# Attention with the values stationary and the probabilities scaled ahead

### Which function is being tuned?

```python
s = jnp.concatenate([s_win.reshape(b_, h_, rows, GRID_W, n_win), s_ctx], axis=-1)
p = jax.nn.softmax(s, axis=-1).astype(v.dtype)
p_win = p[..., :n_win].reshape(b_, h_, rows, GRID_W, kr, GRID_W)
p_ctx = p[..., n_win:]
o = (jnp.einsum('bhrqkc,bhrkcd->bhrqd', p_win, v_band)
     + jnp.einsum('bhrqj,bhjd->bhrqd', p_ctx, v_ctx))
...
branch_a = _fourier_mix(f) @ w_fourier
branch_b = _merge_heads(o_na) @ w_na_out
return (jax.nn.sigmoid(g_a) * branch_a + jax.nn.sigmoid(g_b) * branch_b) @ w_out
```

### What does the change do?

The value product now has V as the stationary operand (64 columns) and the transposed probabilities as the moving one (128 columns), so its output has channels in partitions; the two heads of a step go to the lower and the upper 64 output rows of one PSUM region, which one copy evicts to `OT`. The reciprocal of the row sum can no longer be applied to the output's rows, so VectorE scales the probabilities before TensorE transposes them. The closing transposes and their four uses of PSUM go, and `Oh` and `Ol` are made from `OT` by one cast and one subtraction. The second weight tile of a phase is rounded in step 5 (was 6) and its low part made in step 5 (was 7); the six bias tiles are made in steps 1, 2, 3, 4, 6, 6 (were 1, 2, 3, 5, 6, 7).

```diff
-BIAS_STEP = {1: 0, 2: 1, 3: 2, 5: 3, 6: 4, 7: 5}
+BIAS_STEPS = {1: (0,), 2: (1,), 3: (2,), 4: (3,), 6: (4, 5)}
...
-        def head_out(i):
-            return psum[:, 4 + i % 2, 0:HD]
+        def head_out(n, e):
+            return psum[HD * e:HD * e + HD, 4 + n % 2, 0:P]
+
+        def heads_out(n):
+            return psum[:, 4 + n % 2, 0:P]
...
TensorE, attention
-                        for b in units(n - 2):
-                            h, j = UNIT[b]
-                            pe.wait_ge(s_ptc, C["ptc"].next())
-                            if b == 0:
-                                all_evacuated()
-                            if b >= 2:
-                                pe.wait_ge(s_of, C["of"].next())
-                            vt = VTILES[j] + (8,) if j < QB else (7,)
-                            for t, v in enumerate(vt):
-                                mm = pe.matmul(head_out(b), PT[:, b % 4, t * P:(t + 1) * P],
-                                               V[:, v, h * HD:(h + 1) * HD], start=(t == 0), stop=(t == len(vt) - 1))
-                            mm.then_inc(s_o, 1)
-                            C["o"].next()
+                        pe.wait_ge(s_ptc, C["ptc"].next(2))
+                        if n == 2:
+                            all_evacuated()
+                        if n >= 4:
+                            pe.wait_ge(s_of, C["of"].next())
+                        j = UNIT[2 * n - 4][1]
+                        vt = VTILES[j] + (8,) if j < QB else (7,)
+                        for t, v in enumerate(vt):
+                            for e, b in enumerate(units(n - 2)):
+                                h = UNIT[b][0]
+                                mm = pe.matmul(head_out(n, e), V[:, v, h * HD:(h + 1) * HD],
+                                               PT[:, b % 4, t * P:(t + 1) * P], start=(t == 0),
+                                               stop=(t == len(vt) - 1))
+                        mm.then_inc(s_o, 1)
+                        C["o"].next()
...
-                            pe.wait_ge(s_exp, C["exp"].next())
+                            pe.wait_ge(s_scl, C["scl"].next())
...
TensorE, mixing
-                for c in range(4):
-                    if c == 2:
-                        attention_stored()
-                    u = next_use()
-                    for j in range(T // P):
-                        mm = pe.transpose(bank(u, j // 4, (j % 4) * P, (j % 4 + 1) * P),
-                                          Otok[:, j, c * P:(c + 1) * P], ident[:, :])
-                    filled(mm)
+                attention_stored()
...
ScalarE, attention
-                    if n in (1, 6):
+                    if n in (1, 5):
                         round_tile()
...
VectorE, attention
+                    if 1 <= n <= STEPS:
+                        for b in units(n - 1):
+                            dve.wait_ge(s_exp, C["exp"].next())
+                            dve.reciprocal(stat[:, b % 8, 3:4], stat[:, b % 8, 2:3]).then_inc(s_dve, 1)
+                            C["dve"].next()
+                        for b in units(n - 1):
+                            dve.wait_ge(s_dve, C["dve"].at(1 - b % 2))
+                            w = width(b)
+                            mark(dve.tensor_scalar(pr[:, b % 4, 0:w], pr[:, b % 4, 0:w], stat[:, b % 8, 3:4], None,
+                                                   ALU.mult), "scl")
                     if n < STEPS:
...
                     if n >= 2:
-                        for b in units(n - 2):
-                            h, j = UNIT[b]
-                            dve.wait_ge(s_dve, recip_at[b])
-                            dve.wait_ge(s_o, C["o"].next())
-                            col = (4 * hh + h) * HD
-                            mark(dve.tensor_scalar(Otok[:, j, col:col + HD], head_out(b), stat[:, b % 8, 3:4], None,
-                                                   ALU.mult), "of")
-                    if n in (2, 7):
+                        h, j = UNIT[2 * n - 4]
+                        dve.wait_ge(s_o, C["o"].next())
+                        mark(dve.tensor_copy(OT[:, 2 * hh + h // 2, j * P:(j + 1) * P], heads_out(n)), "of")
+                    if n in (2, 5):
                         low_tile()
...
VectorE, mixing
-                for c in range(4):
-                    u = use_no[0]
-                    dve.wait_ge(s_full, C["full"].next())
-                    split_from(bank(u, 0, 0, LAT), Oh[:, c, 0:LAT], Ol[:, c, 0:LAT])
-                    free(split_from(bank(u, 1, 0, P), Oh[:, c, LAT:T], Ol[:, c, LAT:T]))
+                dve.wait_ge(s_of, C["of"].at())
+                split_from(OT[:, :, :], Oh[:, :, :], Ol[:, :, :])
```

More of the change, by code:

```diff
@@ L48 @@
 TILES = 92
-USES = 203
+USES = 199
 PIECES = 11
@@ L254, in build @@
         Fl = at("Fl", 62592, [P, 5, 256], F32R)
-        Otok = at("Otok", 67712, [P, T // P, NA])
+        OT = at("OT", 67712, [P, 4, T])
         y32 = at("y32", 77952, [P, 4, T])
@@ L307, in query @@
                 return qT[po:po + HD, hp, j * P:(j + 1) * P]
-            return Otok[po:po + HD, j, 256 + hp * P:256 + (hp + 1) * P]
+            return OT[po:po + HD, 2 + hp, j * P:(j + 1) * P]
         def width(i):
@@ L358, in build @@
         s_o = sem("head_output_ready")
+        s_scl = sem("probs_scaled")
         s_of = sem("head_output_stored")
@@ L399, in make @@
                 tile=s_wstart, use=s_free, full=s_full, func=s_func, h=s_h, mods=s_mods, u32=s_u32,
-                sum=s_sum, added=s_added, sqsum=s_sqsum, var=s_var, std=s_std, u=s_u, mean=s_mean, xc=s_xc, sq=s_sq, xn=s_xn, y=s_y, att=s_att, max=s_max,
+                sum=s_sum, added=s_added, sqsum=s_sqsum, var=s_var, std=s_std, u=s_u, mean=s_mean, xc=s_xc, sq=s_sq, xn=s_xn, y=s_y, att=s_att, max=s_max, scl=s_scl,
                 sc=s_sc, exp=s_exp, of=s_of, fill=s_fill, fev=s_fev, pt=s_pt, ptc=s_ptc, o=s_o, mix=s_mix, mrg=s_mrg,
@@ L469, in _ @@
         def _(pe):
-            C = make("tile use full h u mean sum sqsum var att sc max exp pt ptc o of fill fev mix mrg opsplit prod snap tlow".split(), u=0)
+            C = make("tile use full h u mean sum sqsum var att sc max scl pt ptc o of fill fev mix mrg opsplit prod snap tlow".split(), u=0)
             tile, use = C["tile"], C["use"]
@@ L1514, in attention @@
                             act.wait_ge(s_pt, C["pt"].next())
-                            if b >= 4:
+                            if b >= 4 and b % 2 == 0:
                                 act.wait_ge(s_o, C["o"].next())
@@ L1518, in attention @@
                             C["ptc"].next()
-                    if n in (1, 6):
+                    if n in (1, 5):
                         round_tile()
-                C["o"].next(4)
+                C["o"].next(2)
                 use_no[0] += -use_no[0] % 4
@@ L1582, in mixing @@
                 attention()
-                skip(4)
                 def gates(i):
@@ L1623, in _ @@
         def _(dve):
-            C = make("use full func h mods u32 u mean sum sq sqsum added std xc xn att kv max sc exp of fill fev pt o mix mrg ada dve whi ophi opsplit wsum prod snap late add hsum hhi tsum thi tlow".split())
+            C = make("use full func h mods u32 u mean sum sq sqsum added std xc xn att kv max sc exp scl of fill fev pt o mix mrg ada dve whi ophi opsplit wsum prod snap late add hsum hhi tsum thi tlow".split())
             use = C["use"]
@@ L2237, in attention @@
             def attention(hh):
-                recip_at, bias_at = {}, {}
+                bias_at = {}
                 for n in range(STEPS + 2):
+                    if 1 <= n <= STEPS:
[8 more added lines that the diff above has]
+                                                   ALU.mult), "scl")
                     if n < STEPS:
@@ L2256, in attention @@
                         store_piece(hh, n - 1)
[L2257 to L2265, removed]
+                    if n == 1:
+                        dve.wait_ge(s_att, C["att"].next(64 if hh == 0 else 32))
+                    for step in BIAS_STEPS.get(n, ()):
+                        p, kind = divmod(step, 3)
                         for h in (2 * p, 2 * p + 1):
                             g = G[:, h, :, BIAS_OFF[kind]:BIAS_OFF[kind] + WCOLS].rearrange("p r t -> p t r")
-                            slot = 2 * (BIAS_STEP[n] % 2) + h % 2
+                            slot = 2 * (step % 2) + h % 2
                             dve.tensor_tensor(bm[:, slot, 0:256].rearrange("p (t r) -> p t r", r=ROWS),
@@ L2271, in attention @@
                                               ALU.subtract).then_inc(s_dve, 1)
-                            bias_at[BIAS_STEP[n]] = C["dve"].next()
+                            bias_at[step] = C["dve"].next()
                     if n >= 2:
-                        for b in units(n - 2):
-                            h, j = UNIT[b]
-                            dve.wait_ge(s_dve, recip_at[b])
```

(17 more changed lines are left out.)

### What did one profiled run look like?

How to read it: one execution, slowest core, us unless ns; L and a number is a source line. 1 busy time by engine, 2 the same in 40 slices (tenths; PEclk the granted TensorE clock), 3 DMA queues, 4 the chain that set the end, 5 groups by cost and what they waited for, 6 DMA issues and landing times.

```text
span 2651.7 us, 46222 instructions
## 1 busy us (share of the span) xinstructions
PE 2619.6 (99%) x18014; PEld 2589.6 (98%) x18014; DVE 2066.4 (78%) x3929; ACT 1059.4 (40%) x1866; POOL 0.2 (0%) x4
## 2 busy tenths in 40 slices
PE   8999999999999999999999999999999999999998
PEld 8999999999999999999999999999999999999997
DVE  7787986867766888798688888777786568987877
ACT  5145253533222534525352534534332225253453
POOL 0000000000000000000000000000000000000000
PEclk9999999999999999999999999999999999999998
DMA  7433422312333132242223242222313322324321
GB/s 281 138 111 106 166 93 98 120 69 98 112 127 124 67 112 96 93 161 95 96 96 120 87 150 104 95 106 98 114 65 127 137 69 101 115 87 151 113 100 58
DMA packets 77804, 295.38 MB, mean 111 GB/s; under 512 B 25168, under 2 KB 31568, under 8 KB 54096
## 3 DMA queue, kind: packets, MB, share of 16 engines
q1 hardware_dynamic: 51552, 211.16, 22.4%
q10 hardware_dynamic: 26096, 82.16, 8.8%
HBM read 289.62 MB, written 6.82 MB: 112 GB/s over the span
## 4 chain that ended last, share of the span: by engine, by line
PE 93%; DVE 4%; DMA 1%; issue 1%; ACT 1%; SPq 0%; ACTq 0%; DVEq 0%
PE psum L799 10%; PE psum L804 10%; PE psum L803 10%; PE psum L539 5%; PE psum L542 5%; PE psum L541 5%; PE psum L588 4%; PE psum L587 4%; PE psum L584 4%; PE psum L1102 3%; PE psum L1105 3%; PE psum L1104 3%; PE psum L688 2%; PE psum L693 2%; PE psum L692 2%; PE psum L900 2%
## 5 line engine op out<-in xcount | busy, mean ns | idle before, releaser
L804 PE MATMUL psum<-Th,w_lo 128*128 128x320 f32 x1024 | 316.4, 309 | 0.0
L799 PE MATMUL psum<-Th,w_hi 128*128 128x320 f32 x1024 | 316.3, 309 | 0.0
L803 PE MATMUL psum<-Tl,w_hi 128*128 128x320 f32 x1024 | 316.1, 309 | 0.0
L1163 ACT ACTIVATE w_hi<-w_raw 128x2048 fp32r<-128x2048 f32 x96 | 183.5, 1911 | 273.4 <-DVE acc L1728 119.8
L539 PE MATMUL psum<-Hh,w_hi 128*128 128x320 f32 x896 | 277.2, 309 | 3.3 <-DVE Hl L2032 2.4
L542 PE MATMUL psum<-Hh,w_lo 128*128 128x320 f32 x896 | 276.7, 309 | 0.0
L541 PE MATMUL psum<-Hl,w_hi 128*128 128x320 f32 x896 | 276.6, 309 | 0.0
L1645 DVE TENSOR_TENSOR w_lo<-w_raw,w_hi 128x2048 fp32r<-128x2048 f32 x96 | 219.6, 2288 | 54.5 <-ACT w_hi L1163 53.5
L799 PE MATMUL psum<-Uh,w_hi 128*128 128x320 f32 x768 | 237.5, 309 | 0.0
L803 PE MATMUL psum<-Ul,w_hi 128*128 128x320 f32 x768 | 237.2, 309 | 0.0
L804 PE MATMUL psum<-Uh,w_lo 128*128 128x320 f32 x768 | 236.6, 308 | 0.0
(11 more groups left out here) (348 smaller groups left out, 7243.8 us busy)
## 6 DMA issues: line engine op xcount, KB each, us to landing
w_raw<-in_wstream SPq DMA_DIRECT2D x184, 1024.0 KB, 4.8
ada_w<-in_ada ACTq DMA_DIRECT2D x145, 512.0 KB, 3.4
first_w<-in_ada SPq DMA_DIRECT2D x9, 512.0 KB, 14.8
first_w<-in_ada_first SPq DMA_DIRECT2D x6, 512.0 KB, 8.8
gath<-in_rpb SPq DMA_DIRECT2D x128, 24.0 KB, 3.5
G<-gath ACTq DMA_DIRECT2D x4, 768.0 KB, 4.7
X<-in_xT SPq DMA_DIRECT2D x8, 320.0 KB, 15.3
yT<-X SPq DMA_DIRECT2D x8, 192.0 KB, 1.9
```

Of the source, the lines that this page charges most:

```text
L799: m1 = pe.matmul(out, hi[:, k, :], rh, start=(start and k == 0), stop=False, skip_group_check=not start)
L803: pe.matmul(out, hi[:, k, :], rl, start=False, stop=False, skip_group_check=not start)
L804: mm = pe.matmul(out, lo[:, k, :], rh, start=False, stop=(k == 3), skip_group_check=not start)
L1163: act.activation(hi, w_raw[:, r, :, :], ACT.Copy).then_inc(s_whi, 1)
```

### What were the times without the change?

| | |
|---|---|
| time, median of 3 runs | 2649.9 us (2649.89 to 2650.17) |
| the profiled execution's own time | 2653.52 us |
| its span | 2651.7 us |
| TensorE matmul busy | 2619.6 us (99%) |
| TensorE weight load busy | 2589.6 us (98%) |
| VectorE busy | 2066.4 us (78%) |
| ScalarE busy | 1059.4 us (40%) |
| chain that ended last | TensorE 93%, VectorE 4% |
| mean granted TensorE clock | 0.996 |

### What was expected?

TensorE was taken to bound the attention stretch, its value passes paced by loading 128 stationary columns. Gains of 15 us (value passes) and 4.6 us (output transposes), about 19 us, gave 2649.9 - 19 = 2631 us, range 2622 to 2642 us.

### What happened to the run time?

Change in run time: -0.26%.

The changed kernel takes 2644.8 us (median of 20 runs, 2643.6 to 2646.0) against 2651.7 us (2649.9 to 2653.5) before: ratio 0.9974, interval 0.9968 to 0.9981. That is 6.9 us faster, where 19 were forecast, and above the range.

A forecast was written before the change was run, and what follows sets the result against it.

The forecast's parts named there:

- A value pass gets faster: Attention's value passes: loading 64 columns and moving 128 takes 0.07 us a pass instead of 0.118, 5.1 us less a phase.
- those 20 us: Forecast gain of the faster value passes over four phases where TensorE is last; 15 us of it was kept.
- the turning: Twenty TensorE transposes of the outputs, 2.23 us per layer plus a 0.70 us wait; removal saves 2.3 us twice, 4.6 us.
- The sum: The forecast's total gain: 15 us from value passes plus 4.6 us from the outputs' transposes, about 19 us.
- half of the gain: Later attention steps, where VectorE runs without a gap: half kept in three or four steps, so 20 us falls to 15.
- Moving the low part to a longer step: Taking the low part from the short step gives back about 1 us a phase; step 6's two bias tiles take most again.
- The way to a slower kernel: TensorE waits about 0.7 us for scaling in each of 40 steps and loads get no faster: 2673 us; slower 0.04.
- its other half: Second condition of the forecast's slower case: 64 stationary columns load no faster in the value passes.

### Why was the prediction wrong?

The kernel came out at 2644.8 us, 6.9 us faster; 2631 us, in a range from 2622 to 2642, had been forecast. The direction was right, and so was the reason given for the gain; what the new work on VectorE costs was not. The cause of the shortfall is the scaling of the probabilities, which the change puts on VectorE ahead of TensorE's transposes: with the scaling left out the kernel took 2627.9 us, 16.9 us less, and with every instruction kept but two weight-tile subtractions of a phase moved from ahead of it to behind it, 2636.7 us, 8.1 us less. A phase's twelve steps are numbered from 0 to 11 below.

- **A value pass gets faster, 0.118 to 0.07 us, because the load of 128 stationary columns set its pace.** Right: 0.068 us (0.81 us for twelve). Over eight full steps of 0.58 us and two context steps of 0.12 that is 4.9 us of TensorE's work a phase. The row that the reason was read from, score passes with 128 moving columns, had 128 stationary columns as well: it ruled out the moving side as the limit, but that 64 stationary columns load faster was shown only by the changed kernel. The Trainium skill (page "TensorE: Matmul & The Clock Gate", section "LDWEIGHTS (loading the stationary operand)") gives a weight load in ns as the number of columns divided by 1.2, whatever the rows: an estimate of 1.28 us for twelve loads of 128 columns and 0.64 for twelve of 64. The busy time fell from 1.41 to 0.64 us, which agrees for 64 and is a tenth above it for 128.
- **15 of those 20 us reach the end, since VectorE idles 1.8 to 3.5 us in the middle steps.** This is the step that failed. A phase gained 0.9 us in layer 1's first phase and 0.7 us in its second apart from the turning (3.2 us in four phases), not 3.75. The idle time was read as room for the scaling wherever it might stand, but VectorE takes its work in order, and the idle time lay elsewhere. In step 3 the transposes waited 1.20 us for a scaling queued behind a 2.3 us subtraction; in step 6 they waited 0.71 us, after VectorE had itself idled 2.47 us with the scaling in its queue behind the subtraction it could not start. The sum had neither wait. The scaling's own size was nearly right, 0.6 us a step forecast and 0.67 measured. A third wait it lacked, 0.45 us for the first scaling, lengthens step 1 of a layer's first phase from 3.66 to 4.18 us (layer 1), and is gone without the scaling (3.65).
- **In the late steps half of the gain stays.** Too much was kept. There VectorE has no gap, and two scalings add 0.67 us to every step (from the first one's start to the next instruction's). From the scores of step 9 to the gates a phase took 9.42 us with the scaling and 8.16 us without; 11.66 before. Steps 9 and 10 together grew by 0.16 us although their value passes were 1.2 us shorter. The late steps, with the step 1 named above, hold the rest of the scaling's price, the 8.8 us between 2636.7 us (subtractions behind the scalings) and 2627.9 (no scalings).
- **Step 5 was not looked at.** Its passes also got 0.58 us shorter, and it stayed at 6.00 us: 0.50 us is now a wait of the Fourier branch for VectorE to store the low part of the piece before, and that is there without the scaling too. Before, the slower passes covered it.
- **Moving the low part to a longer step gives back 1 us a phase.** That was meant as a gain, and taken off again for two bias tiles in step 6. Right in kind, low in size: with rounding, low part and bias tiles back in their old steps the kernel took 2651.6 us, 6.8 us more in four phases (in its profiled execution a fall of TensorE's clock made up some 0.6 of them), and the change was worth nothing. The two bias tiles cost nothing: with the subtractions behind the scalings step 6 took 5.27 us, and 5.28 with the old steps, where it has one of them.
- **The turning of the outputs saves 2.3 us a layer.** Somewhat less. The twenty transposes at the end of a layer's second phase went, and from the last value passes to the gates 4.10 us became 1.70; 0.58 of that is the faster passes, so the turning gave 1.8 us. TensorE waits 0.82 us there for the last eviction. The cast and subtraction of 2560 elements were off the path, as said: from layer 0's gates to layer 1's first scores it took 1162.4 us in both kernels.
- **The way to a slower kernel: 0.7 us of waiting for scalings in each of 40 steps, and no faster loads.** TensorE did wait for scalings directly, but 8.9 us in the four phases and not 28; the loads of 64 columns were faster, against its other half.

The sum that layer 1's rows give is 0.9 + 0.7 + 1.8 = 3.4 us, twice 6.8 us, against 6.9 measured. That the two meet so closely is in part luck, since the median before also holds executions in which the clock fell (last section): the fastest executions, 2649.9 and 2643.6 us, are 6.3 us apart.

### What carries over to other kernels?

Idle time of an engine is room for new work only at the place where it lies in that engine's order. Before work is put between two engines, write out what stands ahead of it in its queue, also in the step before, and put long work that nobody awaits yet behind it. When one engine's share of a pipelined step shrinks, the gain ends at the next dependency in that same step, so look up each step for what comes second, one by one, and not the mean step.

### What did the runs show of the hardware?

The time of a scaling does not go to nothing with its size. Two scalings of 128x384 take 0.75 us, two of 128x128 0.46 us and two of 128x1 still 0.33 us, so one column in place of 384 saves only 0.42 us; that is part of why scaling one column took only 9.3 us off, and leaving the scaling out 16.9.

In the profiled execution before, TensorE's granted clock fell to half for about 3 us in each phase of layer 0, and in the same place of layer 1 it did not. Windows of the kernel before, layer 0 (us; then busy us and number by engine, TensorE matmul, weight load, VectorE, ScalarE, GpSimd, then granted clock, DMA share and GB/s):

```profile
658.00:660.00 2.00, 1.20 (x13) 1.22 (x11) 2.00 (x13) 1.29 (x5) 0.00 (x0) 1.00 0.92 389
660.00:662.00 2.00, 2.00 (x12) 2.00 (x11) 1.60 (x10) 1.34 (x5) 0.00 (x0) 0.51 0.18 74
662.00:664.00 2.00, 2.00 (x15) 2.00 (x13) 0.86 (x2) 0.32 (x1) 0.00 (x0) 0.64 0.00 0
664.00:666.00 2.00, 2.00 (x20) 2.00 (x20) 1.03 (x5) 1.02 (x3) 0.00 (x0) 1.00 0.00 0
```

0.51 is the level of 1.2 GHz, 1.00 that of 2.4. Just before, TensorE had been busy for 1.20 of 2 us. From the scores of step 9 to the gates that phase took 13.14 us, against 11.66 in layer 1; the other phase of layer 0 lost 1.47 us at the same place (575.37 to 584.40, against 1875.23 to 1882.79) and had 0.5 of it back before the next phase began. The two phases of layer 0 are 5.7 us shorter in the changed kernel's profile, those of layer 1 3.4 us. The difference, 2.3 us, is most of the 3 us by which the spans overstate the gain; another 0.9 us lies ahead of the first phase, which began at 532.43 and 531.56 us, and 0.2 us went the other way behind the last.

The changed kernel's windows at these places show 1.00, although TensorE was busy for only 1.14 to 1.57 us of each 2 us from 656 to 664. With the old steps put back the clock fell to 0.51 in layer 0's second phase, after 2 us (655 to 657) without a matmul, and step 8 took 7.03 us there against 5.76 to 5.79 in the other three phases, which have the same wait of 2.5 us. What decides it stays open. The times go with the clock: of the 13 executions of the kernel before beside the experiments, the six with a mean granted clock of 0.998 took 2649.9 to 2650.4 us, the seven with 0.996 or 0.997 took 2651.3 to 2653.4 us.
